# Where and when the rotary keys of a second sample group are loaded in a paged latent-attention layer

### What is the reference?

```python
PAGE_SIZE, N_HEADS, QK_NOPE_DIM, QK_ROPE_DIM, KV_LORA = 128, 16, 64, 32, 256

def gather_past(j):
    ckv = cache_ckv[page_table, j].reshape(n_seq, -1, KV_LORA)
    kpe = cache_kpe[page_table, j].reshape(n_seq, -1, QK_ROPE_DIM)
    return ckv, kpe

def latent_attend(q_lat, q_pe, c_kv, k_pe, mask):
    s = (jnp.einsum('bqhl,bkl->bhqk', q_lat, c_kv)
         + jnp.einsum('bqhr,bkr->bhqk', q_pe, k_pe)).astype(jnp.float32) * ATTN_SCALE
    s = jnp.where(mask[None, None], s, -jnp.inf)
    p = jax.nn.softmax(s, axis=-1).astype(c_kv.dtype)
    return jnp.einsum('bhqk,bkl->bqhl', p, c_kv)
```

### What does the change do?

The second group's rotary keys go into partitions 96 to 127 of the prompt's query tile `Q`, which the heads (96 rows) don't use, four heads' worth of columns for each sample, so they no longer wait for `KPT`. The queries of that group are packed into the same 32 partitions. GpSimd issues all 64 rotary loads in one row, waiting only for the first group's to land before the second's, and ahead of the four output stores. The second group's steps come one head sooner. SyncE loads the page numbers of samples 6 and 7 before it issues the pages of samples 2 to 4, together with those of samples 4 and 5, where it loaded them behind those pages before.

```diff
-SAMPLE_AT = [[3, 5, 7, 9], [11, 13, 15, 16]]
+SAMPLE_AT = [[3, 5, 7, 9], [10, 12, 14, 15]]
...
+            def rope_keys(B, i):
+                if B == 0:
+                    return KPT
+                return Q[HK:P, 4 * i:4 * i + 4, :].rearrange("p h t -> p (h t)")
...
-                    pe.wait_ge(s_qps, 1 + 4 * SB)
+                    pe.wait_ge(s_qps, 1 + 4 * SB + 4)
...
-                                keys = KPT[:, q2 * 512:(q2 + 1) * 512] if q2 < 2 else kpeT[:, TP + b:TP + b + 1]
-                            t = mm(ps[HP * i:HP * (i + 1), 0:n], qlat[:, k, b, :] if k < KK else qps[:, b, :], keys,
+                                keys = rope_keys(B, i)[:, q2 * 512:(q2 + 1) * 512] if q2 < 2 else kpeT[:, TP + b:TP + b + 1]
+                                if B:
+                                    keys = keys[HK:P] if q2 == 2 else keys
+                            t = mm(ps[HP * i:HP * (i + 1), 0:n],
+                                   qlat[:, k, b, :] if k < KK else qps[:, b, :] if B == 0 else qps[HK:P, b, :], keys,
                                    start=(k == 0), stop=(k == KK))
...
-                    v.tensor_copy(qps[i * DR:(i + 1) * DR, i:TS:SB, g:H:4],
-                                  qpeS[g * DR:(g + 1) * DR, :, i:TS:SB].rearrange("p c b -> p b c"))\
-                     .then_inc(s_qps, 1)
+                    v.tensor_copy(qps[i * DR:(i + 1) * DR, i, g:H:4], qpeS[g * DR:(g + 1) * DR, :, i]).then_inc(s_qps, 1)
+            for g in range(4):
+                v.tensor_copy(qps[HK:P, SB:TS, g:H:4],
+                              qpeS[g * DR:(g + 1) * DR, :, SB:TS].rearrange("p c b -> p b c")).then_inc(s_qps, 1)
...
-            numbers = page_numbers(0)
+            numbers = page_numbers(0, SB + 2)
...
-            load_kpe(numbers)
-            numbers = page_numbers(1)
+            load_kpe(0, numbers[0:2], 0)
+            numbers = numbers[2:] + page_numbers(SB + 2, TS)
+            load_kpe(0, numbers[0:2], 2)
+            pool.wait_ge(s_kpin, 16 * PAGES * SB)
+            load_kpe(1, numbers[2:])
             pool.wait_ge(s_ck, KK)
...
-            arrive(pool, ("ss", 0, 1))
-            load_kpe(numbers)
             moe(1)
...
             load_cache(0, numbers[0])
             load_cache(1, numbers[1])
-            numbers = numbers[2:4] + [page_numbers(SB + i) for i in range(2)]
+            numbers = numbers[2:4] + [page_numbers(SB + i) for i in range(SB)]
             for b in range(2, SB + 1):
                 load_cache(b, numbers[b - 2])
-            numbers += [page_numbers(SB + i) for i in range(2, SB)]
             arrive(sp, ("ss", 0, 1))
```

More of the change, by code:

```diff
@@ L2297, in moe, with page_numbers, load_kpe @@
                         pool.wait_ge(x_dn[l], w + 1)
-            def page_numbers(B):
+            def page_numbers(b0, b1):
                 return [[pool.value_load(pages[0:1, b * PAGES + n:b * PAGES + n + 1], min_val=0, max_val=NPOOL - 1)
-                         for n in range(PAGES)] for b in range(SB * B, SB * (B + 1))]
-            def load_kpe(numbers):
-                for i in range(SB):
+                         for n in range(PAGES)] for b in range(b0, b1)]
+            def load_kpe(B, numbers, at0=0):
+                for i, pg in enumerate(numbers, at0):
                     for n in range(PAGES):
-                        pool.dma_start(KPT[DR * i:DR * (i + 1), n * PAGE:(n + 1) * PAGE],
-                                       a["cache_kpeT"][bass.ds(numbers[i][n], 1)].rearrange("o p f -> p (o f)"))\
+                        at = KPT[DR * i:DR * (i + 1), n * PAGE:(n + 1) * PAGE]
+                        if B:
+                            at = Q[HK:P, 4 * i + n // 2, PAGE * (n % 2):PAGE * (n % 2 + 1)]
+                        pool.dma_start(at,
+                                       a["cache_kpeT"][bass.ds(pg[n], 1)].rearrange("o p f -> p (o f)"))\
                             .then_inc(s_kpin, 16)
```

### What did one profiled run look like?

One profiled execution on the slowest core, in us unless ns is written; L12 is line 12 of the kernel. 1 busy time (PEld: TensorE's weight loads), 2 busy tenths in 40 slices (PEclk: granted clock), 3 DMA queues, 4 the chain that ended last, 5 costly groups with the idle time before them and its releaser, 6 DMA issues.

```text
span 782.6 us, 16338 instructions
## 1 busy us (share of the span) xinstructions
PE 728.6 (93%) x6286; PEld 523.4 (67%) x6286; DVE 339.5 (43%) x1001; ACT 208.0 (27%) x511; POOL 55.0 (7%) x99
## 2 busy tenths in 40 slices
PE   9999999999999779899899999999999998698994
PEld 7886677756666546568676657777766665365582
DVE  2687724533333223225446866245233333133246
ACT  2200333412222111142225744034221122011332
POOL 1501000000000000000043540000000000000000
PEclk9999999999999989999999999999999999799997
DMA  9977994999999999999458784999999999999801
GB/s 342 390 228 215 338 421 156 386 425 424 423 425 424 423 426 425 409 421 420 179 184 278 261 246 167 426 427 378 415 412 419 428 424 423 424 425 412 353 2 57
DMA packets 48912, 271.16 MB, mean 346 GB/s; under 512 B 6960, under 2 KB 17408, under 8 KB 28608
## 3 DMA queue, kind: packets, MB, share of 16 engines
q1 hardware_dynamic: 41520, 258.50, 81.3%
q10 hardware_dynamic: 4416, 6.86, 2.6%
q0 software_dynamic: 2896, 4.72, 2.2%
HBM read 262.69 MB, written 3.88 MB: 341 GB/s over the span
## 4 chain that ended last, share of the span: by engine, by line
PE 41%; DMA 13%; issue 13%; SPq 7%; DVE 4%; POOLq 2%; ACT 1%; POOL 1%; DVEq 0%
PE bank L831 11%; DMA ring<-in_moe_w_gate_up 9%; PE bank L787 7%; PE bank L860 5%; PE bank L667 5%; SPq L2414 5%; DMA arena<-in_moe_w_down 4%; PE bank L874 4%; SPq L2410 2%; POOLq L2301 2%; PE bank L804 1%; PE bank L594 1%; PE bank L754 1%; PE bank L1176 1%; PE bank L896 1%
## 5 line engine op out<-in xcount | busy, mean ns | idle before, releaser
L831 PE MATMUL bank<-ring,arena 128*32 128x256 f32 x1088 | 121.9, 392 | 3.9 <-DMA arena<-in_moe_w_gate_up 3.9
L667 PE MATMUL bank<-arena,ring 128*128 128x264 f32 (+1 forms) x440 | 103.4, 390 | 3.8 <-DVE arena L1733 3.8
L667 PE MATMUL bank<-xn_sq,ring 128*128 128x264 f32 x448 | 101.2, 386 | 0.0
L667 PEld LDWEIGHTS bank<-arena,ring 128*128 128x128 f32 x440 | 83.3, 191 | 21.3 <-DVE arena L1733 4.6
L667 PEld LDWEIGHTS bank<-xn_sq,ring 128*128 128x128 f32 x448 | 85.0, 190 | 15.3 <-issue 0.8
L787 PEld LDWEIGHTS bank<-arena 128*128 128x128 f32 x768 | 87.9, 192 | 8.3 <-issue 8.3
L1569 DVE TENSOR_TENSOR arena<-arena,bank 128x128 f32<-128x128 f32 x34 | 9.8, 288 | 188.4 <-ACT arena L2048 188.4
L787 PE MATMUL bank<-arena 128*128 128x128 f32 (+1 forms) x768 | 91.2, 277 | 0.0
L831 PEld LDWEIGHTS bank<-ring,arena 128*32 128x32 f32 x1088 | 61.6, 113 | 27.1 <-issue 10.7
L874 PE MATMUL bank<-arena 128*128 128x264 f32 x256 | 63.6, 393 | 2.9 <-issue 2.9
L1587 DVE TENSOR_TENSOR hT<-hT,bank 128x264 f32<-128x264 f32 x144 | 60.5, 428 | 10.8 <-PE bank L874 5.2
(11 more groups left out here) (296 smaller groups left out, 943.1 us busy)
## 6 DMA issues: line engine op xcount, KB each, us to landing
ring<-in_moe_w_gate_up SPq DMA_DIRECT2D x28, 2048.0 KB, 20.9
ring<-in_stream SPq DMA_DIRECT2D x34, 1024.0 KB, 15.3
ring<-in_moe_w_down SPq DMA_DIRECT2D x26, 1024.0 KB, 21.1
arena<-in_moe_w_down SPq DMA_DIRECT2D x26, 1024.0 KB, 21.6
arena<-in_moe_w_gate_up SPq DMA_DIRECT2D x12, 2048.0 KB, 21.4
xn_sq<-in_moe_w_gate_up SPq DMA_DIRECT2D x10, 2048.0 KB, 21.5
spare<-in_moe_w_gate_up SPq DMA_DIRECT2D x8, 2048.0 KB, 25.6
ring<-in_moe_w_gate_up SPq DMA_DIRECT2D x8, 1024.0 KB, 27.7
```

The source lines that it names most:

```text
L667: t = mm(ps[:, 0:cols], lhs(k), rhs(k), start=(k == 0), stop=(k == n - 1))
L831: t = mm(bank[2 + r][p0:p0 + U, 0:F].rearrange("p (c f) -> p c f", c=2), x, w[i][:, :, k * F + c * P:k * F + (c + 1) * P], start=(k == 0), ...
```

### What were the times without the change?

| | |
|---|---|
| time, median of 3 runs | 787.07 us (785.09 to 787.7) |
| the profiled execution's own time, and its span | 784.27 us, 782.6 us |
| TensorE busy, over the span | 728.6 us (93%) |
| VectorE, ScalarE, GpSimd busy | 339.5, 208.0, 55.0 us |
| DMA over the span | 346 GB/s mean |
| DMA from 350 to 370 us, from 470 to 480 us, from 500 to 520 us | 422, 27, 425 GB/s |
| 370 to 380 us | TensorE busy 6.19 us, granted clock 0.98 |
| 380 to 390 us | TensorE busy 10.00 us, granted clock 0.85 |

### Faster or slower?

The edit cost 1.2% of the run time.

The changed kernel takes 796.1 us (median; 794.02 to 797.76) against 787.38 us before (785.09 to 788.01): a ratio of 1.0115, 95% interval 1.0081 to 1.0149, slower by 8.7 us. The time lies outside the predicted range of 787.6 to 794.0 us, on the forecast side.

The account below looks back on a forecast made before the run. TensorE was taken as the limit between 425 and 486 us; plus 5.5 us of waiting minus 1.4 us of gap gave 4.1 us, with possibly 1 us for the clock. Forecast 790.9 us, range 787.6 to 794.0.

Parts of the forecast that it names:

- the forecast side: Whole kernel: slower by over 0.3%, given a chance of 0.72.
- Number loads delay the pages to about 426.8 us: SyncE's queue: with 32 number loads ahead, pages of samples 2 to 4 begin at about 426.8, 7.5 us later.
- TensorE waits 5 to 6 us, 5.5 in the sum: Before the first group's scores: pages land at about 441, TensorE stands still some 5 to 6 us, counted as plus 5.5.
- the sum: TensorE's balance: plus 5.5 us of waiting, minus 1.4 us for the removed gap, is 4.1 us.
- A lower clock could add 1 us: TensorE behind the new gap: a lower granted clock, 0.85 seen after idle time at 370 to 380 us, could add 1 us.
- The old gap of 1.37 us goes: TensorE ahead of the second group's scores: the 1.37 us gap, put down to the last rotary keys, is removed.
- The values a head sooner release the ring sooner: Second group's values, which release the DMA ring for weights, come one turning and one head of scores earlier, about 1 us.
- The ring's release moves back about 3 us, and the expert weights with it: DMA ring, where SyncE issued weights again at 480.68: release and expert weights come about 3 us later.
- The rival by which the pages land in time all the same: Pages of samples 2 and 3 land in time; only gap and earlier values count: 784.7 us, no separate chance given.
- the 1.2 us estimated: Before the change, the first group's pages were taken to land at about 433.7, 1.2 us before its scores began.

### Why was the prediction right in direction and wrong in size?

The main cause of the 8.7 us is the order of SyncE's queue: 32 page numbers, at 0.55 us each, now stand ahead of the pages that the first sample group's scores need, instead of 16. The pages begin 7.3 us later, TensorE waits 7.80 us for them and then works 2.4 us longer on those scores at the lower clock. With this order alone, in the kernel before, the time was 796.06 us against 785.96; with it undone in the changed kernel, 785.6 us; with half of the added loads ahead, 790.0 against 786.49 us.

1. *Number loads delay the pages to about 426.8 us.* Right: 426.63.
2. *TensorE waits 5 to 6 us, 5.5 in the sum.* This term was mis-sized: it measured 7.80 us. A first part was arithmetic: pages that land 14.4 us after 426.8, at 441.2, and scores that were ready at 434.94 make 6.3 us, not 5.5. A second was the landing. It had been put at the issue of the last of the 16 pages plus 5.5 us, the median of all 24. In the changed kernel the median was 5.7 us, within 2.7 to 8.9. SyncE issued a page of 256 KB every 12.7 / 23 = 0.55 us, which asks for about 475 GB/s, while the DMA moved 352 GB/s from 430 to 440 us. So a backlog must grow, and the later pages take longer than the early ones; that this alone makes the last awaited page late is worked out from the rates, not tried. What is measured is that the scores could start 15.6 us after the first of the issues, not 14.4. Third, TensorE came to the place 0.6 us sooner in the profiled execution of the changed kernel than in that of before, and so waited that much longer.
3. *A lower clock could add 1 us.* It added 2.38 us (7.83 against 5.45 us of scores). With the gap filled with products of constants the scores took 5.45 us again, so the gap caused it. The price had been read off a stretch of before with 3.8 us of idle time between 370 and 380 us; the granted clock of 0.85 over the 10 us behind it is by itself 1.5 us of lost work. This gap was twice as long, and the scores behind it started at half clock. The sum held nothing for it; it belonged there as a term of its own, not in the range.
4. *The old gap of 1.37 us goes.* It went, and nothing was gained: from the end of the first group's scores to the output projection it took 48.97 us against 48.86. The second group's scores took 6.08 instead of 5.45 us, and with its steps a head sooner TensorE waited 0.79 and 0.29 us for ScalarE. With the steps at their old heads (and the number loads put back) the stretch took 48.07 us, 0.8 us less than before; the kernel's 784.81 us against 785.96 can't be told from no change. The longer scores come with the rotary keys' new place: 6.09 us also with the steps at their old heads, 5.45 us where only the number loads were moved. That it is the narrower products (32 rows in place of 128) that cost it is argued from the timeline, not tried alone.
5. *The values a head sooner release the ring sooner.* By 1.0 us against the output projection (9.6 instead of 8.6 us ahead of it), as said, but it didn't show in the time: with the earlier steps 785.6 us, without them 784.81.
6. *The ring's release moves back about 3 us, and the expert weights with it.* It moved back 8.7 us (from 480.68 to 489.39), as the delay ahead of it was larger. Nothing was made up afterwards: from the first product of the output projection to the end of the span it took 293.4 us, before and after. In the profiled executions of the other kernels this stretch took 292.7 to 295.4 us, so a difference of a us or two there can come with the single execution.

Terms as measured, in the profiled executions: 7.80 + 2.38 + 0.1 = 10.3 us for the stage, less 0.6 us for the earlier arrival, is 9.7; their spans differ by 9.8 us, the medians by 8.7. The sum had 5.5 - 1.4 = 4.1 us. Of the 6.2 us between 10.3 and 4.1, the wait makes 2.3, the lower clock 2.4 and the gain that didn't come 1.5.

The rival by which the pages land in time all the same (784.7 us) fell. In the kernel before the scores started 434.94 - 419.33 = 15.6 us after the first of these pages was issued. Wherever TensorE waited for the pages, the scores started 14.9 to 15.9 us after that issue. So the slack before was not the 1.2 us estimated but 0.7 us at the most and perhaps none, and nearly all of a delay of these pages is paid in full.

### What carries over to other kernels?

A load of a register in front of a DMA cost its queue here as much time as issuing the DMA, 0.55 us: count the loads ahead of the first transfer that someone waits for, and put those for later transfers behind it. A wait that is removed on one side says nothing of what was moved in front of another transfer to remove it; look at each queue for what now comes later, down to the bookkeeping. For the later transfers of a burst the median time to land is too short where they are asked for faster than they drain; read from a run at hand how long after the first issue the waiting engine starts. Price a gap of several us in TensorE with the half clock that follows, as a term of its own.

### What did the runs show of the hardware?

- A page number loaded into a register costs the queue 0.55 us on SyncE (0.267 us the load itself, 0.147 and 0.018 us its arithmetic and assertion, the rest between them). The Trainium skill, page "Runtime: NRT & Kernel Launch", section "Instruction fetch mechanics", puts a TENSOR_LOAD at about 200 ns for each register, where the runtime's own loads are meant. This kernel's loads, of page numbers that lie in SBUF, cost more: 267 ns the load alone, 550 the whole step.
- The clock followed the gap in three ways: behind 7.80 us of idle time the scores began at half clock and returned to full about 5 us later; behind 2.80 us they began at full clock (0.59 us a product), fell to half at about 440.1, 1.2 us after the restart, and were back by 443.65; behind 6.39 us of constant products and 1.80 us of idle time the clock stayed at 1.00. The 2.8 us gap still cost 7.15 - 5.45 = 1.70 us in this way.
- A float32 product of 128x264 appears as two matmuls of 0.225 us, so `fill_in` costs 0.45 us for each.
